# One input panel in six of the feed-forwards gets its low part from GpSimd instead of VectorE

## What was changed

In both feed-forwards the third input panel of chunks 3 to 10 (16 panels in all) is subtracted by GpSimd, as soon as its high part is there. VectorE skips it, TensorE waits for it on a semaphore of its own, and the counts of the other low parts are shifted.

```diff
+POOLED = [ffn_in(l, i) + 2 for l in range(2) for i in range(3, CHUNKS)]
+
+
+def lo_place(w):
+
+    return place(w) - sum(v < w for v in POOLED)
...
+                for w in POOLED[l * len(POOLED) // 2:(l + 1) * len(POOLED) // 2]:
+                    pool.wait_ge(hi_ready, place(w) + 1)
+                    pool.tensor_tensor(split(w)[1], raw(w), split(w)[0].bitcast(F32), ALU.subtract).then_inc(pooled_lo, 1)
...
             def panel_ready(w):
-                pe.wait_ge(lo_ready, place(w) + 1)
+                if w in POOLED:
+                    pe.wait_ge(pooled_lo, POOLED.index(w) + 1)
+                else:
+                    pe.wait_ge(lo_ready, lo_place(w) + 1)
...
-                if w >= W_ALL:
+                if w >= W_ALL or w in POOLED:
                     return
```

More of the change, by code:

```diff
@@ L259, in build @@
         hi_ready, lo_ready, panel_used = sem("hi_ready"), sem("lo_ready"), sem("panel_used")
+        pooled_lo = sem("pooled_lo")
         const_ready, k_prod, k_rot, ks_kept = sem("const_ready"), sem("k_prod"), sem("k_rot"), sem("ks_kept")
```

## The program it belongs to

```python
def conv_ffn(h, ffn_state, w_in, conv_w, conv_b, w_down):
    up, gate = jnp.split(h @ w_in, 2, axis=-1)
    ext = jnp.concatenate([ffn_state.astype(up.dtype), up], axis=1)
    a = dwconv_valid(ext, conv_w) + conv_b
    return (jax.nn.silu(a) * gate) @ w_down, ext[:, -(FFN_CONV_WIDTH - 1):]
```

## Baseline

| what | value |
|---|---|
| median of 3 runs (range) | 450.42 us (449.76 to 450.47) |
| the profiled execution | 450.01 us |
| its spans, first to last instruction, by core | 444.5 to 447.3 us |
| busy: TensorE / VectorE / ScalarE / GpSimd | 94% / 83% / 75% / 6% of the page's span |
| DMA queue q1: moved, share of 16 engines | 129.00 MB, 88.9% |
| `w_lo` on VectorE, 128x1024 | 1218 to 1244 ns each |
| `w_hi` on ScalarE, 128x1024 | 1045 to 1052 ns each |

### Its profile

The page is one execution under the profiler, slowest core; times in us unless marked ns, Lnnn a source line. Parts: engine busy times, 40 slices in busy tenths (PEclk is TensorE's granted clock), DMA queues, the critical chain, the costliest instruction groups (busy, mean ns, idle before and its releaser), DMA issues.

```text
span 447.1 us, 5988 instructions; the slowest of 8 cores (444.5 to 447.3 us)
## 1 busy us (share of the span) xinstructions
PE 418.3 (94%) x2073; PEld 281.5 (63%) x2073; DVE 371.3 (83%) x536; ACT 337.0 (75%) x483; POOL 28.3 (6%) x55
## 2 busy tenths in 40 slices
PE   1999999998999999999999999799999999999983
PEld 1999975666777646556666666456655665666641
DVE  3555769979765679889899999799998988999983
ACT  4526657768766677599999999899675799999881
POOL 1022213000211100000000001000020000000000
PEclk9999999999999999999999999899999999999988
DMA  7999999999985638999999999999999999999901
GB/s 200 318 331 305 336 341 338 331 304 346 337 273 177 195 110 273 320 301 329 341 335 314 334 347 312 327 331 341 320 332 338 337 321 310 339 343 334 312 28 27
DMA packets 37330, 131.74 MB, mean 295 GB/s; under 512 B 4834, under 2 KB 5170, under 8 KB 37092
## 3 DMA queue, kind: packets, MB, share of 16 engines
q1 hardware_dynamic: 36580, 129.00, 88.9%
q10 hardware_dynamic: 720, 2.36, 1.3%
HBM read 128.58 MB, written 2.76 MB: 294 GB/s over the span
## 4 chain that ended last, share of the span: by engine, by line
PE 66%; DVE 20%; ACT 7%; issue 3%; DMA 2%; SPq 1%; ACTq 0%
PE ps L471 15%; PE ps L472 15%; PE ps L473 15%; PE ps L527 9%; DVE w_lo L1086 8%; DVE w_lo_keys L1086 4%; ACT w_hi L773 3%; DMA w_raw<-in_w_ret 2%; ACT w_hi_more L773 2%; PE ps L562 2%; PE ps L643 2%; DVE w_lo_more L1086 2%; PE ps L612 1%; PE ps L614 1%; PE ps L613 1%
## 5 line engine op out<-in xcount | busy, mean ns | idle before, releaser
L1086 DVE TENSOR_TENSOR w_lo<-w_raw,w_hi 128x1024 fp32r<-128x1024 f32 x101 | 123.1, 1244 | 23.8 <-ACT w_hi L773 23.6
L773 ACT ACTIVATE w_hi<-w_raw 128x1024 fp32r<-128x1024 f32 x101 | 104.2, 1052 | 30.6 <-DMA w_raw<-in_w_ret 18.5
L471 PE MATMUL ps<-w_hi,h_hi 128*73 128x512 f32 (+1 forms) x204 | 81.4, 399 | 2.4 <-DVE w_lo L1086 1.1
L472 PE MATMUL ps<-w_hi,h_lo 128*73 128x512 f32 (+1 forms) x204 | 80.3, 394 | 0.0
L1086 DVE TENSOR_TENSOR w_lo_keys<-w_raw_keys,w_hi 128x1024 fp32r<-128x1024 f32 x59 | 70.6, 1218 | 9.4 <-ACT w_hi L773 9.4
L773 ACT ACTIVATE w_hi<-w_raw_keys 128x1024 fp32r<-128x1024 f32 x59 | 61.0, 1049 | 13.2 <-PE ps L473 13.2
L473 PE MATMUL ps<-w_lo,h_hi 128*73 128x512 f32 (+1 forms) x152 | 59.8, 394 | 0.0
L471 PEld LDWEIGHTS ps<-w_hi,h_hi 128*73 128x73 f32 (+1 forms) x204 | 29.1, 142 | 22.4 <-DVE w_lo L1086 2.0
L472 PEld LDWEIGHTS ps<-w_hi,h_lo 128*73 128x73 f32 (+1 forms) x204 | 29.1, 143 | 16.5
L473 PE MATMUL ps<-w_lo_keys,h_hi 128*73 128x512 f32 (+1 forms) x94 | 37.0, 394 | 0.0
L1086 DVE TENSOR_TENSOR w_lo<-w_raw,w_hi_more 128x1024 fp32r<-128x1024 f32 x30 | 36.1, 1218 | 1.0 <-ACT w_hi_more L773 1.0
(11 more groups left out here) (190 smaller groups left out, 780.1 us busy)
## 6 DMA issues: line engine op xcount, KB each, us to landing
w_raw<-in_w_all SPq DMA_DIRECT2D x84, 512.0 KB, 19.0
w_raw_keys<-in_w_all SPq DMA_DIRECT2D x60, 512.0 KB, 19.1
w_raw<-in_w_ret SPq DMA_DIRECT2D x47, 512.0 KB, 18.0
w_raw_more<-in_w_all SPq DMA_DIRECT2D x20, 512.0 KB, 19.2
w_raw_keys<-in_w_ret SPq DMA_DIRECT2D x17, 512.0 KB, 14.9
x_tokens<-in_x_tokens SPq DMA_DIRECT2D x1, 2560.0 KB, 21.8
w_raw<-in_x_feat SPq DMA_DIRECT2D x8, 266.0 KB, 7.6
w_raw_keys<-in_states SPq DMA_DIRECT2D x3, 512.0 KB, 16.5
```

Source lines behind the costliest of these rows:

```text
L471: pe.matmul(out, xh, wh, start=first, stop=False)
L472: pe.matmul(out, xl, wh, start=False, stop=False)
L773: fn(split(w)[0], raw(w), ACT.Copy).then_inc(hi_ready, 1)
L1086: tt(split(w)[1], raw(w), split(w)[0].bitcast(F32), ALU.subtract).then_inc(lo_ready, 1)
```

## Timing with the edit

Change in run time: +1.9%.

The changed kernel takes 458.63 us (458.41 to 459.08) where the kernel before takes 450.44 us beside it: a ratio of 1.0189, 95% interval 1.0172 to 1.0206. That is 8.2 us slower.

The account below looks back on a forecast made before the run. The prediction took TensorE to bound the feed-forwards and counted 0.4 to 0.75 us of lateness for each, 0.8 to 1.5 us together, little of it regained. It forecast 451.5 us, range 449.8 to 453.6.

Parts of the forecast that it names:

- TensorE sets the pace and the low parts come just in time: Middle of a feed-forward: TensorE busy without a gap over 40 us; low parts ready 0.4 and 0.6 us before TensorE takes them.
- VectorE gets back as much as it loses, so its list stays where it was: Feed-forward chunks: 1.22 us of each chunk leaves VectorE, about 1.1 us is lost beside GpSimd, so its list does not move.
- The contention: Second panel of a feed-forward chunk: VectorE's low part, slowed about 1.1 us beside GpSimd, would end 0.75 us late.
- A late panel shifts TensorE once, and the next chunks fit: Each feed-forward: one shift of TensorE, 0.4 to 0.75 us, then larger margins; 0.8 to 1.5 us for both together.
- GpSimd's own lateness: Third panel of a chunk: GpSimd's subtraction, estimated at 3.5 us, would end 0.35 us after TensorE wants it.
- The way to the other side: Feed-forwards, if GpSimd hardly slows VectorE: ScalarE waits less, margins grow, and the time is 449.2 us; chance of faster 0.16.
- the hand-over at the end of each feed-forward: End of each feed-forward: would come about 0.6 us earlier if GpSimd hardly slows VectorE.

## Review

### Why the prediction was wrong

The direction was right, the size was not: about 1 us slower was forecast, 451.5 us with a range up to 453.6, and 458.63 us were measured, 8.2 us slower.

The main cause of the loss is that GpSimd's subtraction and VectorE's subtractions for the low parts shut each other out, in every chunk (256 features of a feed-forward, six panels of weights from chunk 3 on), and that the two engines which prepare the panels, ScalarE and VectorE, thereby fall behind TensorE. A low part that met GpSimd's operation took 3.41 us instead of 1.22. With such subtractions added to the kernel before, for which nothing waited, it took 468.87 us in place of 449.91; with GpSimd only filling memory at the same places of the changed kernel, and TensorE held to wait for that in the same way, 449.09 us.

The Trainium skill, SBUF — State Buffer, section Who interferes with whom, states that an instruction of VectorE with two SBUF inputs contends with a GpSimd instruction that reads SBUF, not with one that only writes it, and that the pair of ports is locked, not shared. These runs agree on both counts: 3.41 us beside a subtraction, 1.22 us beside a fill.

Point by point:

- **TensorE sets the pace and the low parts come just in time.** Right in the main. In the first feed-forward TensorE's chunk was 8.59 us without a gap; in the second it lost about 0.8 us once, in a chunk of 9.4 us. ScalarE and VectorE wait for each other in every chunk, VectorE for the high parts, ScalarE for the convolution and the product; this ring had a pace of 8.40 us. What the prediction didn't draw from that is how small the reserve was: 0.2 us in a chunk.
- **VectorE gets back as much as it loses, so its list stays where it was.** This step failed first. The contention was sized at 1.1 us from the retention stage of the kernel before, where three low parts beside GpSimd took 4.77 us. Low parts in a row overlap: four took 4.62 us, so three take about 3.5 and not 3.66, and the loss there was 1.3 us. It fell on little more than one low part (the three are summed up below), and part of GpSimd's time ran beside VectorE's operations on PSUM, which stayed at 0.70 us. In the feed-forwards the loss is about 1.7 us for each subtraction, and about 1.0 us was saved: VectorE was busy for 371.3 us before, 381.9 us with the subtractions on GpSimd and 354.6 us with fills in their place. And the saving was worth little: with the 16 low parts off VectorE and GpSimd only filling, the ring still took 8.40 us for a chunk, because VectorE then waits for ScalarE's high parts.
- **A late panel shifts TensorE once, and the next chunks fit.** This step failed with it, and it is where the size went. The delay isn't a panel's, it is the ring's: VectorE's late convolution and product hold up ScalarE's silu and rounding, and with them the next high parts. ScalarE's waits before the silu, 16 in the two feed-forwards, rose from 3.4 to 13.5 us. A chunk of the ring rose from 8.40 to 9.15 us, over TensorE's 8.59, so the loss comes again in chunk after chunk: 16 x 0.56 = 9.0 us as a rough sum.
- **GpSimd's own lateness, 0.35 us at the panel.** The operation was put at 3.5 us, by halving the 3.62 us of two operations of 532 elements and scaling to 1024. But the second of those had itself waited: it is recorded with 2.33 us, from 1.30 us after the first began. The subtraction took 2.40 us when it got in at once, and up to 3.78 us when VectorE was first. The matmuls' waits put down to it are 1.3 us in the whole profiled execution: it exists and is the small part.
- **The way to the other side, a gain of about 1 us if GpSimd hardly slows VectorE.** The kernel with fills is this case: 449.09 us against 449.91, by the ratio of 0.9985 a gain of about 0.7 us. That the size is near is luck. The prediction put the gain, 0.6 us each that it worked out from no row, at the hand-over at the end of each feed-forward, and there TensorE's marks are no closer than before (28.6 or 29.9 us from the last chunk of the first feed-forward to the next mark, in both kernels). The gain lies in the one chunk of the second feed-forward in which TensorE had lost time: 9.36 to 9.40 us on all eight cores before, 8.60 to 8.64 us with the fills. And the condition doesn't hold for a subtraction.

The rows of the retention stage behind two of these points: the three low parts, shortest, median and longest in ns, and GpSimd's second operation.

```profile
L1086 DVE TENSOR_TENSOR w_lo<-w_raw,w_hi x3: 1215/1346/2362, 67.7 to 71.3; 128x1024 fp32r<-128x1024 f32 x3
...
67.92 2.33 POOL L351 TENSOR_TENSOR k_rotated<-k_rotated,k_cross 128x532 f32<-128x532 f32 x1
...
74.39 4.62 DVE L1086 TENSOR_TENSOR w_lo<-w_raw,w_hi 128x1024 fp32r<-128x1024 f32 x4
```

The rough sum of 9.0 us lies above the measured 8.2. Read at TensorE's own marks, from the first chunk of the first feed-forward to the last of the second, the kernel before took 222.45 us (median of the eight cores) and the changed kernel 230.73: 8.3 us more. Between these marks each feed-forward has seven chunks at the ring's pace, not eight, and the kernel before lost 0.8 us in one of them itself. How the rest divides between the chunks and the hand-over differs from core to core and stays open.

### What to carry to other kernels

Before work goes to GpSimd, look at what VectorE runs beside it: here two operations that both read two SBUF inputs took turns, so an elementwise subtraction moved there cost VectorE 1.7 us to save 1.0. Look for the ring behind the engine that is busy without a gap: engines that wait on each other once in a chunk have a pace of their own (here 8.40 against 8.59 us), and a delay inside that ring returns in every chunk, once the reserve of 0.2 us is used up. Time freed on an engine of the ring is worth something only where that engine isn't waiting for the next one already.

### What the hardware showed that was not expected

- GpSimd's operation doesn't get in just by being first in the record. With extra subtractions in the kernel before, two of them were each recorded 0.07 us ahead of a low part. One took 1.90 us, and the two low parts behind it 4.03 us in place of 2.35. The other, recorded at 226.73 us, let four operations of VectorE with two SBUF inputs pass and ended 5.54 us later: it got in at VectorE's next pause, and then it was the low part behind it that waited (2.60 us). So the recorded length of an operation of GpSimd can contain a wait.
- Fills of GpSimd, 128x1024 in 0.95 us each, cost VectorE's low parts in the feed-forwards nothing: none took over 1.23 us.
- On a chip that granted TensorE 0.88 and 0.91 of its clock, the kernel before took 479.5 us, and the 19.0 us of the extra subtractions shrank to 2.2 us: on a core with a clock of 0.874 TensorE's chunk took 9.75 us, as long as the slowed ring (9.77).
